# Scan with two heads transposed at once and grams in two banks; feed-forward in by a step of Strassen, its output in DRAM

## Chip, cores and metric

One core of one Trainium2 chip. The metric is the device time in microseconds (us) of one execution, median of three runs.

## What is computed

Two blocks on 1024 tokens of width 1024. The change touches the RWKV scan of the first and the gated feed-forward of the second:

```python
def step(s, inp):                       # per head: 8 heads of 64, two directions, 256 + 1024 tokens
    r_t, w_t, k_t, v_t, kk_t, b_t = inp
    sa = jnp.einsum('bhij,bhj->bhi', s, kk_t)
    s = s * w_t[:, :, None, :] - sa[..., None] * b_t[:, :, None, :] + v_t[..., None] * k_t[:, :, None, :]
    y = jnp.einsum('bhij,bhj->bhi', s, r_t) if emit else None
    return s, y
...
n2 = _rmsnorm(h, pre_ffn_gain[l])
gu = jnp.einsum('bsd,df->bsf', n2, w_ffn_in[l])          # 1024 x 1024 by 1024 x 5632
ff = jax.nn.silu(gu[..., :D_FF]) * gu[..., D_FF:]        # D_FF = 2816
ff = jnp.einsum('bsf,fd->bsd', ff, w_ffn_out[l])
```

## The kernel before

The stages run one after another. The scan takes 20 chunks of 64 tokens, both directions side by side; heads lie in two halves of the partitions, so its products are pairs of 64x64 pieces. In each chunk the scaled fields are turned by products with the identity, grams are formed, a triangular matrix is inverted in steps that go from TensorE to ScalarE or VectorE and back, and meanwhile the state and output of the chunk before are formed. Feed-forward in multiplies 22 tiles of gate and up weights by the whole x, each value split into a high and a low part with three products; two sets of four PSUM banks alternate, and its output stays in SBUF. Feed-forward out reads it from there.

Of the kernel before, what the change touches and what calls it, by code (L numbers as in the profile page):

```python
# [13 lines left out]
P = 128  # L14
# [1435 lines left out]
def rwkv_scan_stage(nc, ap, ident, FE, Y):  # L1450

    NP2 = HEADS // 2
    with Stage(nc, "scan") as st:
        tri = st.sb("tri", [P, 4, P])
        masks = st.sb("masks", [P, 10, C])
        one = st.sb("one", [P, 1])
# [29 lines left out]
            "step_a", "step_b", "power", "r_out", "ss_out", "tt_out", "w_mm", "w_out", "u_mm", "u_out", "s_mm", "ys_mm", "y_out", "s_sum", "s_out",  # L1486
# [30 lines left out]
        with nc.Block() as block:  # L1517
# [30 lines left out]
            def _(pe):  # L1548
# [4 lines left out]

                def sums(n, d):
                    s, b, f = e[d], bank[d], F[d][n % 3]
                    pe.wait_ge(s[f"loaded{n % 3}_"], 64 * (n // 3 + 1))
                    if n:
                        pe.wait_ge(s["g_out"], n)
                    for hb in HALF:
                        pe.matmul(b[0][hb, 0:256], tri[hb, 2 * d, hb], flat(f[hb, 3, :, :]), start=True, stop=True)  # L1560
                    for h in range(NP2):
                        mm = pairs(b[0], 256 + h, 1, f[:, 3, h, :], one[:, :])
                    mm.then_inc(s["sums"], 1)

                def turn(n, d):
                    s, b = e[d], bank[d]
                    for to, left, need in ((1, qk[d][n % 2], 2), (2, qa[d], 4)):
                        pe.wait_ge(s["scaled"], 4 * n + need)
                        if n:
                            if to == 1:  # L1570
                                pe.wait_ge(s["power"], 5 * n)
                            else:
                                pe.wait_ge(s["tt_out"], n)
                        for x in range(2):
                            for h in range(NP2):
                                for hb in HALF:
                                    mm = pe.matmul(b[to][hb, x * 256 + h * C:x * 256 + (h + 1) * C], left[hb, x, h, :], ident[hb, hb], start=True, stop=True)
                        mm.then_inc(s["turned"], 1)

                def grams(n, d):  # L1580
                    s, b = e[d], bank[d]
# [3 lines left out]
                    for x, to in ((1, 2), (0, 0)):  # L1585
                        for h in range(NP2):
                            mm = pairs(b[to], h * P, P, KB[d][:, x, h, :], AR[d][n % 2][:, h, :, :].rearrange("p x t -> p (x t)"))
                        mm.then_inc(s["grams"], 1)

                def step(n, k, ds=(0, 1)):  # L1590
                    for d in ds:
# [23 lines left out]
                        if k in B_AT:  # L1615
                            if k == 2:
                                pe.wait_ge(s["ga"], n + 1)
# [7 lines left out]
                def mix_w(n):  # L1625
                    for d in range(2):
                        s, b = e[d], bank[d]
# [5 lines left out]
                        for h in range(NP2):  # L1633
                            pairs(b[3], h * C, C, AR[d][n % 2][:, h, 0, :], S[d][n % 2][:, h, :], True, False)
                            mm = pairs(b[3], h * C, C, GK[d][n % 2][:, h, 0, :], F[d][n % 3][:, 1, h, :], False, True)
                        mm.then_inc(s["w_mm"], 1)

                def mix_u(n):
                    for d in range(2):
# [3 lines left out]
                        for h in range(NP2):  # L1643
                            mm = pairs(b[3], 256 + h * C, C, TT[d][n % 2][:, h, :], Wm[d][:, h, :])
                        mm.then_inc(s["u_mm"], 1)

                def mix_s(n):
                    for d in range(2):
                        s, b, f = e[d], bank[d], F[d][n % 3]
                        pe.wait_ge(s["u_out"], n + 1)  # L1650
                        for h in range(NP2):
                            pairs(b[3], 256 + h * C, C, qk[d][n % 2][:, 0, h, :], f[:, 1, h, :], True, False)
                            mm = pairs(b[3], 256 + h * C, C, qk[d][n % 2][:, 1, h, :], Un[d][:, h, :], False, True)
                        mm.then_inc(s["s_mm"], 1)

                def mix_y(n, d, h):
                    s, b = e[d], bank[d]
                    if h == 0:
                        pe.wait_ge(s["s_out"], n + 1)
                        pe.wait_ge(s["gr"], n + 1)  # L1660
                    pairs(b[3], h * C, C, AR[d][n % 2][:, h, 1, :], S[d][n % 2][:, h, :], True, False)
                    pairs(b[3], h * C, C, GK[d][n % 2][:, h, 1, :], F[d][n % 3][:, 1, h, :], False, False)
                    mm = pairs(b[3], h * C, C, GR[d][n % 2][:, h, :], Un[d][:, h, :], False, True)
# [3 lines left out]
                pieces = {0: ((0, 0), (0, 1), (0, 2), (0, 3)), 2: ((1, 0),), 4: ((1, 1),), 5: ((1, 2),), 6: ((1, 3),)}  # L1667
# [3 lines left out]
                pe.wait_ge(cleared, 5)  # L1671
                for d in range(2):
                    sums(0, d)
                for n in range(NCH + 1):
# [25 lines left out]
            def _(act):  # L1700
# [23 lines left out]
                def gram_out(n):  # L1724
                    for x, to, done in ((1, GA, "ga"), (0, GB, "g_out")):
                        for d in range(2):
                            s = e[d]
                            act.wait_ge(s["grams"], 2 * n + 2 - x)
# [4 lines left out]
                            nc.scalar.copy(to[d][:, :, :, :], bank[d][2 * x][:, :].rearrange("p (h x t) -> p h x t", x=2, t=C)).then_inc(s[done], 1)  # L1733
# [41 lines left out]
            def _(pool):  # L1775
# [12 lines left out]
                pool.wait_ge(cleared, 5)  # L1788
                for d in range(2):
                    shift(0, d)  # L1790
                for n in range(NCH):
                    for d in range(2):
                        s = e[d]
                        pool.wait_ge(s["ga"], n + 1)
# [8 lines left out]
                    for d in range(2):  # L1803
                        s = e[d]
                        pool.wait_ge(s["g_out"], n + 1)
# [15 lines left out]
            def _(dve):  # L1821
                dve.memset(one[:, :], 1.0).then_inc(cleared, 1)
# [1383 lines left out]
def ffn_in_stage(nc, ap, xT, hT, begun, idle=0):  # L3206
# [3 lines left out]
    turns = FF // P // 2  # L3210
    wv = ffn_in_weights(ap)
    with Stage(nc, "ffi") as st:
        w = [begun.tile[:, u, :, :] for u in range(2)]
        wh = [st.sb(f"wh{u}", [P, KT, P], F32R) for u in range(2)]
        wl = [st.sb(f"wl{u}", [P, KT, P], F32R) for u in range(2)]
        g = st.sb("g", [P, LAT])
        acc = [[st.ps(f"acc{b}{i}") for i in range(4)] for b in range(2)]
        w_in = begun.landed
        high_out, low_out, summed = ([st.sem(f"{n}{u}") for u in range(2)] for n in ("high_out", "low_out", "summed"))
        silu, done = st.sem("silu"), st.sem("done")  # L3220

        def tiles(eng, tile):

            with eng.Fori(0, turns - 1) as j:
                tile(j * 2, 0, (j, 1))
                tile(j * 2 + 1, 1, (j + 1, 0))
            tile(2 * turns - 2, 0, (turns - 1, 1))
            tile(2 * turns - 1, 1, None)

        with nc.Block() as block:  # L3230
            @block.sync
            def _(sp):
                def tile(t, b, following):
                    if following is not None:
                        for u in range(2):
                            sp.wait_ge(low_out[u], t + 1)
                            sp.dma_start(w[u][:, :, :], wv[following[0], following[1], u]).then_inc(w_in[u], 16)

                tiles(sp, tile)

            @block.tensor
            def _(pe):
                pe.sem_inc(done, 2)
                run_idle(pe, acc[0][0][:, :], xT[0][:, 0, 0:P], xT[0][:, 0, 0:512], idle)

                def tile(t, b, following):
                    pe.wait_ge(done, t + 1)
                    for u in range(2):
                        pe.wait_ge(low_out[u], t + 1)
                        for h in range(2):  # L3250
                            for k in range(KT):
                                for n, (v, x) in enumerate(((wh, 0), (wh, 1), (wl, 0))):
                                    mm = pe.matmul(acc[b][2 * u + h][:, :], v[u][:, k, :], xT[x][:, k, h * 512:(h + 1) * 512],  # L3253
                                                   start=(k == 0 and n == 0), stop=(k == KT - 1 and n == 2))
                        mm.then_inc(summed[u], 1)

                tiles(pe, tile)
                if idle:
                    pe.wait_ge(done, 2 * turns + 1)
                    run_idle(pe, acc[0][0][:, :], xT[0][:, 0, 0:P], xT[0][:, 0, 0:512], 6)  # L3260

            @block.scalar
            def _(act):
                def split(t, u):
                    act.wait_ge(w_in[u], t * 16 + 16)
                    nc.scalar.copy(wh[u][:, :, :], w[u][:, :, :]).then_inc(high_out[u], 1)  # L3266

                for u in range(2):
                    split(0, u)

                def tile(t, b, following):
                    act.wait_ge(summed[0], t + 1)
                    if following is not None:
                        split(t + 1, 0)
                    act.wait_ge(done, t + 2)
                    for h in range(2):
                        nc.scalar.activation(g[:, h * 512:(h + 1) * 512], acc[b][h][:, :], ACT.Silu).then_inc(silu, 1)
                    if following is not None:
                        act.wait_ge(summed[1], t + 1)
                        split(t + 1, 1)  # L3280

                tiles(act, tile)

            @block.vector
            def _(dve):
                def split(t, u):
                    dve.wait_ge(high_out[u], t + 1)
# [343 lines left out]
```

## Time and profile before

| | us |
|---|---|
| median of 3 runs (range) | 4226.48 (4226.01 to 4226.91) |
| profiled execution | 4228.34 |
| its span | 4226.5 |
| TensorE busy | 3827.8 (91%) |
| VectorE, ScalarE, GpSimd busy | 1771.8, 1455.8, 744.2 |
| first to last copy of the scan's A and R (40, two a chunk) | 1816.7 to 2361.3 |
| first to last product of feed-forward in | 3480.7 to 3960.2 |
| first product of feed-forward out | 3966.7 |

Busy time is the union over the span; matmuls overlap, so the mean of one is longer than its share of the busy time. One float32 product shows as two records on TensorE in the scan.

### The profile page before, as it was taken

The page shows a single profiled execution, that of the slowest core. Times are in us where ns is not written, and L with a number is a line of the kernel's source. Part 1 is how long each engine was busy: PE and PEld are TensorE (multiplying, and loading weights), DVE is VectorE, ACT ScalarE, POOL GpSimd, SP SyncE. Part 2 cuts the span into 40 slices and gives each one's busy share as a digit, 9 for nine tenths or more (in the row PEclk, how much of TensorE's full clock was granted, in tenths as well). Part 3 has the DMA queues.
Part 4 walks back from the last instruction along what each step waited for, and adds up shares of the span by engine and source line. Part 5 has one row for each costly group of instructions (what it writes and reads, how often), then busy time and mean ns, then how long its engine had stood idle before and what let it go on. Part 6 is the DMA issues. An engine that isn't in the chain of part 4 may idle for free. (4 is left out here: it accounts for less than half of the span.)

```text
span 4226.5 us, 84112 instructions
## 1 busy us (share of the span) xinstructions
PE 3827.8 (91%) x35254; PEld 3287.2 (78%) x35254; DVE 1771.8 (42%) x3238; ACT 1455.8 (34%) x3111; POOL 744.2 (18%) x599
## 2 busy tenths in 40 slices
PE   8999989999899987589999879798968889999998
PEld 2789988777789986288999648678957778888886
DVE  3323345555543123845555468663124451111234
ACT  2211167555541111733333350052126652121133
POOL 0000065110100085134334351110003100000001
PEclk9999999999999998799999879899988999999999
DMA  9223363120522376632222341142245321111121
GB/s 356 73 84 113 104 134 77 26 48 8 193 87 95 98 230 202 272 83 58 73 67 64 92 167 40 55 174 77 98 171 127 116 104 45 50 49 45 38 94 72
DMA packets 295485, 439.64 MB, mean 104 GB/s; under 512 B 77053, under 2 KB 216861, under 8 KB 290841
## 3 DMA queue, kind: packets, MB, share of 16 engines
q1 hardware_dynamic: 294850, 429.59, 32.2%
q8 instruction: 261, 4.28, 0.4%
q10 hardware_dynamic: 288, 5.07, 0.3%
q14 instruction: 86, 0.70, 0.1%
HBM read 315.63 MB, written 123.93 MB: 104 GB/s over the span
## 5 line engine op out<-in xcount | busy, mean ns | idle before, releaser
L416 PE MATMUL g_acc<-g_wh,l_x_high 128*128 128x320 f32 (+5 forms) x1824 | 590.2, 324 | 12.3 <-DVE g_o L464 7.6
L416 PE MATMUL g_acc<-g_wh,l_x_low 128*128 128x320 f32 (+5 forms) x1824 | 588.4, 323 | 0.0
L416 PE MATMUL g_acc<-g_wl,l_x_high 128*128 128x320 f32 (+5 forms) x1824 | 588.3, 323 | 0.0
L416 PEld LDWEIGHTS g_acc<-g_wh,l_x_high 128*128 128x128 f32 x1824 | 345.2, 189 | 19.6 <-DVE g_o L464 7.9
L416 PEld LDWEIGHTS g_acc<-g_wl,l_x_high 128*128 128x128 f32 x1824 | 345.6, 189 | 2.7
L416 PEld LDWEIGHTS g_acc<-g_wh,l_x_low 128*128 128x128 f32 x1824 | 344.9, 189 | 2.3
L440 ACT COPY g_o<-g_acc 128x320 f32<-128x320 f32 (+6 forms) x120 | 54.6, 455 | 768.7 <-PE g_acc L416 745.7
L464 DVE COPY g_o<-g_acc 128x320 f32<-128x320 f32 (+6 forms) x120 | 62.5, 523 | 574.1 <-PE g_acc L416 543.6
L3253 PE MATMUL ffi_acc<-l4a_x_high,ffi_wh 128*128 128x512 f32 x704 | 274.2, 390 | 0.0
L3253 PE MATMUL ffi_acc<-l4a_x_low,ffi_wh 128*128 128x512 f32 x704 | 274.1, 389 | 0.0
L3253 PE MATMUL ffi_acc<-l4a_x_high,ffi_wl 128*128 128x512 f32 x704 | 273.9, 389 | 0.0
L54 DVE TENSOR_TENSOR ffi_wl<-l4a_first_w,ffi_wh 128x1024 fp32r<-128x1024 f32 x44 | 53.8, 1225 | 385.7 <-ACT ffi_wh L3266 385.7
L3473 POOL TENSOR_TENSOR g_x<-g_x,g_o 128x512 f32<-128x512 f32 x8 | 11.1, 1396 | 910.1 <-ACT g_o L3411 910.0
L860 POOL TENSOR_TENSOR na_bias<-na_table,na_mask 128x640 f32<-128x640 f32 x40 | 60.9, 1552 | 538.4 <-DMA na_mask<-in_window_mask 537.8
L3253 PEld LDWEIGHTS ffi_acc<-l4a_x_high,ffi_wh 128*128 128x128 f32 x704 | 132.3, 188 | 27.9 <-issue 0.5
L3253 PEld LDWEIGHTS ffi_acc<-l4a_x_high,ffi_wl 128*128 128x128 f32 x704 | 132.3, 188 | 27.7
L3253 PEld LDWEIGHTS ffi_acc<-l4a_x_low,ffi_wh 128*128 128x128 f32 x704 | 132.3, 188 | 27.3
L3266 ACT CAST ffi_wh<-l4a_first_w 128x1024 fp32r<-128x1024 f32 x44 | 46.3, 1054 | 269.0 <-PE ffi_acc L3253 266.0
L3386 PE MATMUL g_acc<-g_wh,g_hh 128*128 128x512 f32 x352 | 137.0, 389 | 1.7 <-DVE g_wl L54 1.7
L2094 POOL TENSOR_TENSOR g_cu<-g_cu,g_ctaps 128x1536 f32<-128x1536 f32 x24 | 85.5, 3563 | 299.8 <-DMA g_cu<-s_U 299.6
L3386 PE MATMUL g_acc<-g_wl,g_hh 128*128 128x512 f32 x352 | 136.9, 389 | 0.0
L3386 PE MATMUL g_acc<-g_wh,g_hl 128*128 128x512 f32 x352 | 136.9, 389 | 0.0
(523 smaller groups left out, 9154.2 us busy)
## 6 DMA issues: line engine op xcount, KB each, us to landing
scan_F<-s_FE SPq DMA_DIRECT2D x160, 192.0 KB, 3.9
s_FE<-feat_f SPq DMA_DIRECT2D x10, 2304.0 KB, 7.8
l4a_first_w<-in_w_ffn_in SPq DMA_DIRECT2D x44, 512.0 KB, 3.8
g_cu<-s_U SPq DMA_DIRECT2D x24, 768.0 KB, 5.2
pj_o<-s_O SPq DMA_DIRECT2D x26, 512.0 KB, 4.4
front_w<-in_attn_ada_w SPq DMA_DIRECT2D x8, 1536.0 KB, 10.8
front_w<-in_rec_ada_w SPq DMA_DIRECT2D x8, 1536.0 KB, 12.4
g_wr<-in_w_ffn_out SPq DMA_DIRECT2D x44, 256.0 KB, 2.8
```

Source lines behind the costliest of these rows:

```text
L54: return eng.tensor_tensor(to, src, hi.bitcast(F32), ALU.subtract)
L416: mm = pe.matmul(acc[r][:, 0:it["n"]], left, right, start=(k == 0 and q == 0), stop=(k == kt - 1 and q == 2))
L440: nc.scalar.copy(o[r][:, 0:it["n"]], acc[r][:, 0:it["n"]]).then_inc(emptied[r], 1)
L464: dve.tensor_copy(o[r][:, 0:it["n"]], acc[r][:, 0:it["n"]]).then_inc(emptied[r], 1)
L860: pool.tensor_tensor(bias[h % 2][:, c, CTX:SMAX], table[h % 2][:, off * HD:off * HD + 640], mask[:, c, :], ALU.add).then_inc(bias_ready, 1)
L2094: link(pool.tensor_tensor(u[:, :, :], u[:, :, :], self.taps[c % 2][:, :, :], ALU.mult))
L3253: mm = pe.matmul(acc[b][2 * u + h][:, :], v[u][:, k, :], xT[x][:, k, h * 512:(h + 1) * 512], start=(k == 0 and n == 0), stop=(k == KT - 1 ...
L3266: nc.scalar.copy(wh[u][:, :, :], w[u][:, :, :]).then_inc(high_out[u], 1)
L3386: mm = pe.matmul(acc[m][:, :], a[s][:, m * P:(m + 1) * P], v[s][:, :], start=(place == "first" and i == 0), stop=(place == "last" and i == 2))
L3473: pool.tensor_tensor(x[m][:, 0, :], x[m][:, 0, :], o[m][:, 0, :], ALU.add).then_inc(out_a, 1)
```

## The change

In the scan one transpose turns two heads at once, after which a head's channels lie in the half given by its parity; `own` heads have tokens and channels in the same half, `cross` heads in different halves. Grams of the two kinds go to two banks, and the products that join tokens and channels run own and cross in turn, with waits between. In feed-forward in tiles 0 and 1 are multiplied as before, the other 20 by seven half-size products with sums of weights and of x; the output is stored to DRAM, and feed-forward out loads it again in both halves.

```diff
+                own = [(b, 2 * j + b) for j in range(NP2 // 2) for b in range(2)]
+                cross = [(b, 2 * j + 1 - b) for j in range(NP2 // 2) for b in range(2)]
+
+                def tok(b, h):
+                    return HALF[b], slice(h * C, (h + 1) * C), h
+
+                def chan(b, h):
+                    g = h - h % 2 + b
+                    return HALF[h % 2], slice(256 + g * C, 256 + (g + 1) * C), g
+
+                def slot(b, h):
+                    return h // 2 + 2 * (h % 2 != b)
...
-                    for hb in HALF:
-                        pe.matmul(b[0][hb, 0:256], tri[hb, 2 * d, hb], flat(f[hb, 3, :, :]), start=True, stop=True)
-                    for h in range(NP2):
-                        mm = pairs(b[0], 256 + h, 1, f[:, 3, h, :], one[:, :])
+                        pe.wait_ge(s["g_out"], 2 * n)
+                    pe.matmul(b[0][:, 0:256], tri[:, 2 * d, :], flat(f[:, 3, :, :]), start=True, stop=True)
+                    for j in range(NP2 // 2):
+                        mm = pe.matmul(b[0][:, 256 + 2 * j:258 + 2 * j], flat(f[:, 3, 2 * j:2 * j + 2, :]), side[:, :], start=True, stop=True)
...
-                            for h in range(NP2):
-                                for hb in HALF:
-                                    mm = pe.matmul(b[to][hb, x * 256 + h * C:x * 256 + (h + 1) * C], left[hb, x, h, :], ident[hb, hb], start=True, stop=True)
+                            for j in range(NP2 // 2):
+                                mm = pe.transpose(b[to][:, x * 256 + j * P:x * 256 + (j + 1) * P], flat(left[:, x, 2 * j:2 * j + 2, :]), ident[:, :])
...
-                    for x, to in ((1, 2), (0, 0)):
-                        for h in range(NP2):
-                            mm = pairs(b[to], h * P, P, KB[d][:, x, h, :], AR[d][n % 2][:, h, :, :].rearrange("p x t -> p (x t)"))
-                        mm.then_inc(s["grams"], 1)
+                    for x in (1, 0):
+                        for j in range(2):
+                            for to, some in ((bank[d][2], own), (bank[d][0], cross)):
+                                for b, h in some[2 * j:2 * j + 2]:
+                                    ch, _, g = chan(b, h)
+                                    at = (1 - x) * 256 + j * P
+                                    mm = pe.matmul(to[HALF[b], at:at + P], KB[d][ch, x, g, :], AR[d][n % 2][ch, g, :, :].rearrange("p x t -> p (x t)"), start=True, stop=True)
+                    mm.then_inc(s["grams"], 2)
...
-                        for h in range(NP2):
-                            pairs(b[3], h * C, C, AR[d][n % 2][:, h, 0, :], S[d][n % 2][:, h, :], True, False)
-                            mm = pairs(b[3], h * C, C, GK[d][n % 2][:, h, 0, :], F[d][n % 3][:, 1, h, :], False, True)
+                        for b, h in cross:
+                            t, to, _ = tok(b, h)
+                            pe.matmul(b3[t, to], gk[t, slot(b, h), 0, :], f[t, 1, h, :], start=(h < 2), stop=False)
+                        for b, h in own:
+                            t, to, _ = tok(b, h)
+                            pe.matmul(b3[t, to], ar[t, chan(b, h)[2], 0, :], st0[t, chan(b, h)[2], :], start=False, stop=False)
+                        for b, h in own:
+                            t, to, _ = tok(b, h)
+                            mm = pe.matmul(b3[t, to], gk[t, slot(b, h), 0, :], f[t, 1, h, :], start=False, stop=False)
+                        mm.then_inc(s["w_half"], 1)
+                    for d in range(2):
+                        s, b3, ar, st0 = e[d], bank[d][3], AR[d][n % 2], S[d][n % 2]
+                        pe.wait_ge(s["w_half"], n + 1)
+                        for b, h in cross:
+                            t, to, _ = tok(b, h)
+                            ch, _, g = chan(b, h)
+                            mm = pe.matmul(b3[t, to], ar[ch, g, 0, :], st0[ch, g, :], start=False, stop=(h >= 2))
                         mm.then_inc(s["w_mm"], 1)
...
+                def mix_s(n, d, some):
+                    s, b3, f = e[d], bank[d][3], F[d][n % 3]
+                    pe.wait_ge(s["u_out"] if some is own else s["s_half"], n + 1)
+                    for i in (0, 2):
+                        for b, h in some[i:i + 2]:
+                            ch, to, _ = chan(b, h)
+                            pe.matmul(b3[ch, to], qk[d][n % 2][HALF[b], 0, h, :], f[HALF[b], 1, h, :], start=True, stop=False)
+                        for b, h in some[i:i + 2]:
+                            ch, to, _ = chan(b, h)
+                            mm = pe.matmul(b3[ch, to], qk[d][n % 2][HALF[b], 1, h, :], Un[d][HALF[b], h, :], start=False, stop=True)
+                    mm.then_inc(s["s_half"] if some is own else s["s_mm"], 1)
...
+                def mix_y(n, d):
+                    s, b3, ar, st0 = e[d], bank[d][3], AR[d][n % 2], S[d][n % 2]
+                    pe.wait_ge(s["s_out"], n + 1)
+                    pe.wait_ge(s["gr"], n + 1)
+                    for b, h in cross:
+                        t, to, _ = tok(b, h)
+                        ch, _, g = chan(b, h)
+                        mm = pe.matmul(b3[t, to], ar[ch, g, 1, :], st0[ch, g, :], start=(h < 2), stop=False)
+                    mm.then_inc(s["y_half"], 1)
...
+                        pe.wait_ge(s["y_half"], n - CCH + 1)
...
-                        mix_s(n - 1)
+                        mix_s(n - 1, 0, own)
+                        mix_s(n - 1, 1, own)
                     if n < NCH:
                         grams(n, 1)
+                    if n:
+                        mix_s(n - 1, 0, cross)
+                        mix_s(n - 1, 1, cross)
                     for k in range(8):
                         if n < NCH and k < 2:
                             step(n, 1, (k,))
                         elif n < NCH:
                             step(n, k)
+                        if n and emits(n - 1) and k == 0:
+                            mix_y(n - 1, 0)
+                            mix_y(n - 1, 1)
                         for d, h in pieces.get(k, ()):
                             if n and emits(n - 1):
-                                mix_y(n - 1, d, h)
+                                mix_y_rest(n - 1, d, h)
...
-                            nc.scalar.copy(to[d][:, :, :, :], bank[d][2 * x][:, :].rearrange("p (h x t) -> p h x t", x=2, t=C)).then_inc(s[done], 1)
+                            for i, b in enumerate((2, 0)):
+                                nc.scalar.copy(to[d][:, 2 * i:2 * i + 2, :, :], bank[d][b][:, (1 - x) * 256:(2 - x) * 256].rearrange("p (h x t) -> p h x t", x=2, t=C)).then_inc(s[done], 1)
...
+PLAIN = 2
+
+PLACES = {"A11": 0, "A12": 1, "A21": 2, "S1": 2, "A22": 3, "S2": 4, "S3": 5, "S4": 6}
+
+PRODUCTS = (("A11", (0, 0), 0), ("S1", "T1", 1), ("S2", "T2", 2), ("A12", (1, 0), 0), ("S4", (1, 1), 1), ("S3", "T3", 3), ("A22", "T4", 2))
+SUMS = ("T1", "T2", "T4", "T3")
...
+                def tile(t):
+                    seen = set()
+                    for name, x, b in PRODUCTS:
+                        place = PLACES[name]
+                        pe.wait_ge(low_out[place], preps(t, place))
+                        if name == "A12":
+                            pe.wait_ge(p1_out, t - PLAIN + 1)
+                        if name == "S4":
+                            pe.wait_ge(p5_out, t - PLAIN + 1)
+                        if name == "A22":
+                            pe.wait_ge(u2_out, t - PLAIN + 1)
+                        if type(x) is str:
+                            if t == PLAIN:
+                                pe.wait_ge(t_ready, SUMS.index(x) + 1)
+                            hi, lo = th[x], tl[x]
+                        else:
+                            hi, lo = part(xT[0], *x), part(xT[1], *x)
+                        multiply(acc[t % 2][b][:, :], place, hi, lo, True, True).then_inc(product, 1)
+
+                for t in range(tiles):
+                    if t >= 2:
+                        pe.wait_ge(done, t - 1)
+                    (plain_tile if plain(t) else tile)(t)
...
+                def split(t, name):
+                    place = PLACES[name]
+                    for i in range(2):
+                        act.wait_ge(w_in[i], 16 * (t + 1))
+                    if uses(t, place):
+                        act.wait_ge(product, uses(t, place))
+                    if name[0] == "S":
+                        act.wait_ge(ws_out, 4 * (t - PLAIN) + int(name[1]))
+                    nc.scalar.copy(wh[:, place, :, :], raw(name)).then_inc(high_out[place], 1)
+
+                def total(i):
+                    act.wait_ge(seq, (3, 5, 7, 10)[i])
+                    nc.scalar.copy(th[SUMS[i]][:, :, :], mix[:, :, :]).then_inc(t_high, 1)
...
+                def weight_sums(t):
+                    for i in range(2):
+                        dve.wait_ge(w_in[i], 16 * (t + 1))
+                    n = 4 * (t - PLAIN)
+                    s1, s2, s3, s4 = (ws[:, i, :, :] for i in range(4))
+                    dve.tensor_tensor(s1, raw("A21"), raw("A22"), ALU.add).then_inc(ws_out, 1)
+                    dve.wait_ge(ws_out, n + 1)
+                    dve.tensor_tensor(s2, s1, raw("A11"), ALU.subtract).then_inc(ws_out, 1)
+                    dve.tensor_tensor(s3, raw("A11"), raw("A21"), ALU.subtract).then_inc(ws_out, 1)
+                    dve.wait_ge(ws_out, n + 2)
+                    dve.tensor_tensor(s4, raw("A12"), s2, ALU.subtract).then_inc(ws_out, 1)
...
+                def total(i):
+                    (h11, l11), (h12, l12), (h21, l21), (h22, l22) = (x_of(k, n) for k in range(2) for n in range(2))
+                    a = mix[:, :, :]
+                    if i:
+                        dve.wait_ge(t_ready, i)
+                    steps = {"T1": ((h12, h11, ALU.subtract), (a, l12, ALU.add), (a, l11, ALU.subtract)), "T2": ((h22, a, ALU.subtract), (a, l22, ALU.add)),
+                             "T4": ((a, h21, ALU.subtract), (a, l21, ALU.subtract)), "T3": ((h22, h12, ALU.subtract), (a, l22, ALU.add), (a, l12, ALU.subtract))}
+                    for left, right, op in steps[SUMS[i]]:
+                        link(dve.tensor_tensor(a, left, right, op))
+                    dve.wait_ge(t_high, i + 1)
+                    low(dve, tl[SUMS[i]][:, :, :], a, th[SUMS[i]][:, :, :]).then_inc(t_ready, 1)
...
+                    if more:
+                        weight_sums(t + 1)
+                        split(t + 1, "A11")
+                        split(t + 1, "S1")
+                    dve.wait_ge(product, before(t) + 3)
+                    dve.wait_ge(p1_out, x + 1)
+                    dve.wait_ge(done, t)
+                    dve.tensor_tensor(u, p1, own[2][:, :], ALU.add).then_inc(u2_out, 1)
+                    dve.wait_ge(u2_out, x + 1)
+                    dve.wait_ge(p5_out, x + 1)
+                    dve.tensor_tensor(p5, p5, u, ALU.add).then_inc(q_out, 1)
...
+                            sp.wait_ge(h_low, j * 2 + (half * kt + s + 1))
+                            sp.dma_start(hr[s][:, :], HT[2:].rearrange("(j s) p n -> s j p n", s=2)[s, j]).then_inc(h_in[s], 16)
...
+                    act.wait_ge(h_in[s], (n + (2 - s)) * 8)
+                    nc.scalar.copy(hh[s][:, :], hr[s][:, :]).then_inc(h_high, 1)
```

## Rows read from the trace of the kernel before

**Rows 1.** Groups of TensorE instructions by line, scan, 2015.8 to 2361.3 us.
```profile
L1551 PE MATMUL scan_bank<-scan_AR,scan_KB 64*64 64x128 f32 x772 | 47.5, 269 | 0.0
...
L1577 PE MATMUL scan_bank<-main_ident,scan_qa 64*64 64x64 f32 x768 | 28.1, 219 | 3.2 <-issue 3.2
L1577 PE MATMUL scan_bank<-main_ident,scan_qk 64*64 64x64 f32 x768 | 27.3, 218 | 1.4 <-issue 1.4
...
L1551 PE MATMUL scan_bank<-scan_one,scan_F 64*64 64x1 f32 x384 | 13.9, 189 | 0.0
```

**Rows 2.** Windows view, scan and feed-forward in: length, busy by engine, clock.
```profile
core 0: us, PE busy (x) PEld busy (x) DVE busy (x) ACT busy (x) POOL busy (x), PEclk, DMA share, GB/s
...
1928.00:2361.30 433.30, 415.24 (x12533) 401.89 (x12530) 219.91 (x541) 156.59 (x419) 164.00 (x210) 1.00 0.26 63
...
3480.70:3960.80 480.10, 480.10 (x2117) 397.52 (x2117) 78.14 (x86) 92.68 (x106) 0.00 (x0) 1.00 0.16 46
```

**Rows 3.** Groups of VectorE instructions by line, 3478 to 4226 us.
```profile
L54 DVE TENSOR_TENSOR ffi_wl<-l4a_first_w,ffi_wh 128x1024 fp32r<-128x1024 f32 x44 | 53.8, 1225 | 385.7 <-ACT ffi_wh L3266 385.7
...
L3301 DVE TENSOR_TENSOR l_hT<-ffi_g,ffi_acc 128x512 f32 x40 | 25.5, 680 | 0.0
```

More of the change, by code:

```diff
@@ L1455, in rwkv_scan_stage @@
         masks = st.sb("masks", [P, 10, C])
-        one = st.sb("one", [P, 1])
+        side = st.sb("side", [P, 2])
         unit = st.sb("unit", [P, C])
@@ L1821, in _ @@
             def _(dve):
-                dve.memset(one[:, :], 1.0).then_inc(cleared, 1)
+                dve.memset(side[:, :], 0.0).then_inc(cleared, 1)
+                dve.wait_ge(cleared, 1)
+                for b in range(2):
+                    dve.memset(side[HALF[b], b:b + 1], 1.0).then_inc(cleared, 1)
                 for d in range(2):
@@ L3213, in ffn_in_stage @@
         w = [begun.tile[:, u, :, :] for u in range(2)]
-        wh = [st.sb(f"wh{u}", [P, KT, P], F32R) for u in range(2)]
-        wl = [st.sb(f"wl{u}", [P, KT, P], F32R) for u in range(2)]
+        wh = st.sb("wh", [P, 7, K2, P], F32R)
+        wl = st.sb("wl", [P, 7, K2, P], F32R)
+        ws = st.sb("ws", [P, 4, K2, P])
+        th = {n: st.sb(f"th_{n}", [P, K2, N2], F32R) for n in SUMS}
+        tl = {n: st.sb(f"tl_{n}", [P, K2, N2], F32R) for n in SUMS}
+        mix = st.sb("mix", [P, 4, N2])
@@ L3216, in ffn_in_stage @@
+        p1, p5, u, c12 = (mix[:, i, :] for i in range(4))
+        c2 = st.sb("c2", [P, N2])
         g = st.sb("g", [P, LAT])
+        h = [st.sb(f"h{b}", [P, LAT]) for b in range(2)]
         acc = [[st.ps(f"acc{b}{i}") for i in range(4)] for b in range(2)]
         w_in = begun.landed
[L3219 to L3228, printed above, removed]
+        names = ("ws_out", "product", "p1_out", "p5_out", "u2_out", "q_out", "c11_out", "u3_out", "c12_out", "c2_out", "silu", "done", "t_high", "t_ready", "seq")
@@ new lines, in ffn_in_stage, with plain, blocks @@
+        ws_out, product, p1_out, p5_out, u2_out, q_out, c11_out, u3_out, c12_out, c2_out, silu, done, t_high, t_ready, seq = (st.sem(n) for n in names)
+        stored = [st.sem(f"stored{b}") for b in range(2)]
+        high_out = [st.sem(f"high_out{i}") for i in range(7)]
+        low_out = [st.sem(f"low_out{i}") for i in range(7)]
+        def plain(t):
+            return t < PLAIN
+        def blocks(t):
+            return ("A11", "A12", "A21", "A22") if plain(t) else tuple(p[0] for p in PRODUCTS)
@@ new lines, in before, with uses, preps @@
+        def before(t):
+            return sum(2 if plain(i) else 7 for i in range(t))
+        def uses(t, place):
+            last = 0
+            for i in range(t):
+                for n, name in enumerate(blocks(i)):
+                    if PLACES[name] == place:
+                        last = before(i) + (n // 2 + 1 if plain(i) else n + 1)
+            return last
+        def preps(t, place):
+            return sum(any(PLACES[name] == place for name in blocks(i)) for i in range(t + 1))
@@ L3232, in _ @@
             def _(sp):
[L3233 to L3239, printed above, removed]
+                for t in range(1, tiles):
+                    for name in blocks(t - 1):
+                        sp.wait_ge(low_out[PLACES[name]], preps(t - 1, PLACES[name]))
+                    for i in range(2):
+                        sp.dma_start(w[i], wv[t // 2, t % 2, i]).then_inc(w_in[i], 16)
+                    if t >= 2:
+                        sp.wait_ge(done, t - 1)
+                        sp.dma_start(HT[t - 2], h[t % 2][:, :]).then_inc(stored[t % 2], 16)
@@ L3241, in _ @@
+                for t in (tiles - 2, tiles - 1):
+                    sp.wait_ge(done, t + 1)
+                    sp.dma_start(HT[t], h[t % 2][:, :]).then_inc(stored[t % 2], 16)
+                for b in range(2):
+                    sp.wait_ge(stored[b], 16 * (tiles // 2))
             @block.tensor
             def _(pe):
-                pe.sem_inc(done, 2)
                 run_idle(pe, acc[0][0][:, :], xT[0][:, 0, 0:P], xT[0][:, 0, 0:512], idle)
[L3246 to L3255, printed above, removed]
@@ L3257, in _, with multiply, plain_tile @@
-                tiles(pe, tile)
+                def multiply(to, place, hi, lo, first, last):
+                    for k in range(K2):
+                        for n, (v, x) in enumerate(((wh, hi), (wh, lo), (wl, hi))):
+                            mm = pe.matmul(to, v[:, place, k, :], x[:, k, :], start=(first and k == 0 and n == 0), stop=(last and k == K2 - 1 and n == 2))
+                    return mm
+                def plain_tile(t):
+                    for i in range(2):
+                        for k in range(2):
+                            pe.wait_ge(low_out[2 * i + k], preps(t, 2 * i + k))
+                        for n in range(2):
+                            for k in range(2):
+                                mm = multiply(acc[t % 2][2 * i + n][:, :], 2 * i + k, part(xT[0], k, n), part(xT[1], k, n), k == 0, k == 1)
+                        mm.then_inc(product, 1)
@@ L3262, in _ @@
             @block.scalar
             def _(act):
[L3264 to L3280, printed above, removed]
@@ L3282, in _ @@
-                tiles(act, tile)
+                def split(t, name):
+                    place = PLACES[name]
+                    for i in range(2):
+                        act.wait_ge(w_in[i], 16 * (t + 1))
+                    if uses(t, place):
+                        act.wait_ge(product, uses(t, place))
+                    if name[0] == "S":
+                        act.wait_ge(ws_out, 4 * (t - PLAIN) + int(name[1]))
+                    nc.scalar.copy(wh[:, place, :, :], raw(name)).then_inc(high_out[place], 1)
@@ new lines, in total, with silus @@
+                def total(i):
+                    act.wait_ge(seq, (3, 5, 7, 10)[i])
+                    nc.scalar.copy(th[SUMS[i]][:, :, :], mix[:, :, :]).then_inc(t_high, 1)
+                def silus(t, n, of):
+                    nc.scalar.activation(g[:, n * N2:(n + 1) * N2], of, ACT.Silu).then_inc(silu, 1)
+                for name in blocks(0):
+                    split(0, name)
+                total(0)
+                total(1)
+                for t in range(tiles):
+                    more = t + 1 < tiles
+                    if plain(t):
+                        for name in blocks(t + 1):
+                            if name in ("A22", "S3") and t + 1 == PLAIN:
+                                continue
+                            split(t + 1, name)
+                        if t + 1 == PLAIN:
+                            total(2)
+                            total(3)
+                            split(t + 1, "S3")
+                            split(t + 1, "A22")
+                        act.wait_ge(product, before(t) + 1)
+                        if t:
+                            act.wait_ge(done, t)
+                        for n in range(2):
+                            silus(t, n, acc[t % 2][n][:, :])
+                        continue
+                    if t == PLAIN:
+                        act.wait_ge(t_ready, 4)
+                    act.wait_ge(product, before(t) + 1)
+                    nc.scalar.copy(p1, acc[t % 2][0][:, :]).then_inc(p1_out, 1)
+                    if more:
+                        split(t + 1, "A11")
+                    act.wait_ge(product, before(t) + 2)
+                    if t > PLAIN:
+                        act.wait_ge(c2_out, 2 * (t - PLAIN))
+                    nc.scalar.copy(p5, acc[t % 2][1][:, :]).then_inc(p5_out, 1)
+                    if more:
+                        split(t + 1, "S1")
+                        split(t + 1, "S2")
+                    act.wait_ge(c11_out, t - PLAIN + 1)
+                    act.wait_ge(done, t)
+                    silus(t, 0, p1)
+                    if more:
+                        split(t + 1, "A12")
+                        split(t + 1, "S4")
+                    act.wait_ge(c12_out, t - PLAIN + 1)
+                    silus(t, 1, c12)
+                    if more:
+                        split(t + 1, "S3")
+                        split(t + 1, "A22")
@@ L3305, in _, with split @@
-                tiles(dve, tile)
-def ffn_out_stage(nc, w, gain, hT, H2, out, idle=0):
+                def split(t, name):
+                    place = PLACES[name]
+                    dve.wait_ge(high_out[place], preps(t, place))
+                    low(dve, wl[:, place, :, :], raw(name), wh[:, place, :, :]).then_inc(low_out[place], 1)
+                def weight_sums(t):
+                    for i in range(2):
+                        dve.wait_ge(w_in[i], 16 * (t + 1))
[7 more added lines that the diff above has]
+                    dve.tensor_tensor(s4, raw("A12"), s2, ALU.subtract).then_inc(ws_out, 1)
@@ L3312, in ffn_out_stage @@
+def ffn_out_stage(nc, ident, w, gain, HT, H2, out, idle=0):
     kt = FF // P
@@ L3315, in ffn_out_stage @@
         wr = [st.sb(f"wr{s}", [P, 512]) for s in range(2)]
+        hr = [st.sb(f"hr{s}", [P, LAT]) for s in range(2)]
         wh = [st.sb(f"wh{s}", [P, 512], F32R) for s in range(2)]
@@ L3328, in ffn_out_stage @@
         w_in = [st.sem(f"w_in{s}") for s in range(2)]
+        h_in = [st.sem(f"h_in{s}") for s in range(2)]
         x_in = [st.sem(f"x_in{r}") for r in range(LT)]
@@ L3578, in build @@
                               z_out=lambda m: rows(H2)[m], following=begun, idle=IDLE * 22)
[L3579 to L3581 removed]
+                ffn_in_stage(nc, ap, xT, HT, begun, idle=IDLE * 5)
+            ffn_out_stage(nc, ident, ap["w_ffn_out_2"][0], ap["post_ffn_gain_2"][0], HT, H2, out[0], idle=IDLE * 10)
 def edge_places():
```

148 lines of the change are left out of this document (95 added, 53 removed).

## Prediction

> TensorE bounds both places. In the scan it runs nearly without a gap, 415.2 of 433.3 us busy at full clock [rows 2]; twelve chunks there hold 345.5 us, 28.8 us a chunk, in about 10,080 TensorE records, 34 ns each. In feed-forward in it is busy for all 480.1 us, 227 ns a product [rows 2].
>
> Scan, per chunk: the turns cost (28.1+27.3)/12 = 4.6 us. They become 16 transposes in place of 128 records; at the pace of the 128-column grams, twice 61 ns because two of those ran side by side, that is about 1.9 us, so 2.7 us go. The column sums cost 13.9/12 = 1.2 us and lose about 0.8. The grams cost 47.5/12 = 4.0 us [rows 1]; with own and cross pieces in two banks I expect about 1.2 of it back. Against this stand three new waits of TensorE on its own results per direction and smaller copies with a longer chain to the first step, about 1 us. Net 3.7 us, times 20 chunks: 74 us.
>
> Feed-forward in: twenty tiles run 84 products for 96, 240 x 0.227 = 54 us. The sums of x are one-time work: fourteen VectorE operations of 2048 elements, each about twice the 1.2 us row [rows 3], plus four casts. Half of that lies behind the second plain tile, and the fourth product waits for it: about 23 us of TensorE idle, and 2 more of low clock. Afterwards VectorE has twenty operations of 0.68 us, 13.7 us, under a 19 us tile [rows 3], so TensorE stays fed. Storing the last tile and reading it back adds 6 us before feed-forward out. Net 23 us.
>
> Sum: 4226 - 74 - 23 = 4129 us.
>
> Slower happens most readily if the scan's chunk is bound by its chain of dependent steps and the new waits lengthen it by 2.5 us: +50 - 23, some 4253 us.
>
> I predict 4130 us, range 4080 to 4180; faster by over 0.2% 0.91, within 0.2% 0.02, slower 0.07.

## The result, and the profile after

The changed kernel takes 4162.81 us (median of 4 runs, 4153.47 to 4166.93) against 4226.24 (4225.99 to 4226.91): ratio 0.9847, 95% interval 0.9831 to 0.9862, 64 us less. The profiled execution took 4163.54 us, with a span of 4161.8. By stage, from the first and last starts that the traces show:

| | before | after | difference, us |
|---|---|---|---|
| up to the scan's first copy of A and R | 1816.7 | 1811.6 | -5.1 |
| first to last copy of A and R | 544.6 | 504.9 | -39.7 |
| from there to the first product of feed-forward in | 1119.4 | 1121.3 | +1.9 |
| feed-forward in, first product to the idle products behind it | 479.5 | 449.2 | -30.3 |
| from there to the first product of feed-forward out | 6.6 | 12.5 | +5.9 |
| from there to the end of the span | 259.7 | 262.3 | +2.6 |

A and R are the scaled fields that ScalarE copies out of PSUM once a chunk and direction, so their copies mark the chunks. Feed-forward gives about 22 us, the stretch up to it about 43. The page of the kernel after (parts 1 and 4, first lines):

```profile
span 4161.8 us, 78814 instructions
...
PE 3726.6 (90%) x32214; PEld 3183.5 (76%) x32214; DVE 1986.2 (48%) x3578; ACT 1507.0 (36%) x3320; POOL 748.9 (18%) x599
...
issue 3%; PE 3%; POOL 0%; DMA 0%; DVE 0%; ACT 0%; POOLq 0%; SPq 0%; DVEq 0%
```

The windows view of the kernel after, for the stretches that answer to [rows 2]:

```profile
1918.00:2316.50 398.50, 375.51 (x10410) 352.69 (x10412) 225.37 (x541) 161.62 (x479) 167.06 (x210) 1.00 0.28 68
3437.70:3887.30 449.60, 429.81 (x1873) 354.66 (x1874) 285.21 (x422) 137.52 (x234) 0.00 (x0) 0.97 0.24 74
```

In the scan TensorE is a little less full, 375.5 of 398.5 us (94%, before 96%). In feed-forward in it is no longer gapless: 20 us idle, and a mean granted clock of 0.97. TensorE's waits in feed-forward in (what it waited for: us, times, longest) show one long gap:

```profile
PE ffi_acc L3354 <- ACT ffi_mix L3437: 16.1, 1, 16.1
PE ffi_acc L3354 <- ACT ffi_mix L3443: 3.1, 1, 3.1
PE ffi_acc L3354 <- DVE ffi_wl L54: 1.3, 2, 0.7
```

L3437 copies the first product of tile 2 out of PSUM; it stands behind the sums of x in ScalarE's order. The second half of those sums starts on VectorE at 3485.65 us. Shortly ahead of that VectorE had stood idle for 10 us behind a weight cast of ScalarE, which itself waited for a product of tile 1 (timelines of both engines):

```profile
3482.58 1.14 ACT L3403 CAST ffi_wh<-ffi_ws 128x512 fp32r<-128x512 f32 x2 [10.31 <-PE ffi_acc L3354]
...
3483.23 1.29 DVE L54 TENSOR_TENSOR ffi_wl<-ffi_ws,ffi_wh 128x512 fp32r<-128x512 f32 x2 [10.24 <-ACT ffi_wh L3403]
...
3485.65 2.28 DVE L3491 TENSOR_TENSOR ffi_mix<-ffi_mix,l4a_x_high 128x2048 f32<-128x2048 f32 x1
```

VectorE's groups by line answer to [rows 3]: the sums of x take 2.3 us an operation, and an operation of 512 elements costs 0.68 us, as before.

```profile
L54 DVE TENSOR_TENSOR ffi_wl<-ffi_ws,ffi_wh 128x512 fp32r<-128x512 f32 x80 | 54.6, 684 | 10.2 <-ACT ffi_wh L3403 10.2
...
L3491 DVE TENSOR_TENSOR ffi_mix<-ffi_mix,l4a_x_low 128x2048 f32<-128x2048 f32 x6 | 13.7, 2292 | 0.2
...
L54 DVE TENSOR_TENSOR ffi_tl_T<-ffi_mix,ffi_th_T 128x2048 fp32r<-128x2048 f32 x4 | 9.2, 2292 | 8.2 <-ACT ffi_th_T L3407 8.2
```

Where the scan's gain comes from is best read from one chunk with output. The timeline of TensorE (start, us, line, operation) before shows two turns of one direction, its grams and its sums:

```profile
2099.83 1.10 PE L1577 MATMUL scan_bank<-main_ident,scan_qk 64*64 64x64 f32 x32
2100.77 1.10 PE L1577 MATMUL scan_bank<-main_ident,scan_qa 64*64 64x64 f32 x32
2101.70 1.92 PE L1551 MATMUL scan_bank<-scan_AR,scan_KB 64*64 64x128 f32 x32
2103.45 0.28 PE L1551 MATMUL scan_bank<-scan_F,scan_qk 64*64 64x64 f32 x4
...
2112.38 0.60 PE L1560 MATMUL scan_bank<-scan_F,scan_tri 64*64 64x256 f32 x4
2112.81 0.58 PE L1551 MATMUL scan_bank<-scan_one,scan_F 64*64 64x1 f32 x16
2113.25 0.66 PE L1551 MATMUL scan_bank<-scan_M,scan_SS 64*64 64x64 f32 x16
```

The same after:

```profile
2102.32 0.66 PE L1592 MATMUL scan_bank<-main_ident,scan_qk 128*128 128x128 f32 x4
2102.81 0.60 PE L1592 MATMUL scan_bank<-main_ident,scan_qa 128*128 128x128 f32 x4
2103.34 1.10 PE L1606 MATMUL scan_bank<-scan_AR,scan_KB 64*64 64x128 f32 x32
2104.26 0.28 PE L1687 MATMUL scan_bank<-scan_F,scan_qk 64*64 64x64 f32 x4
...
2107.69 0.68 PE L1551 MATMUL scan_bank<-scan_mid,scan_SS 64*64 64x64 f32 x16 [0.58 <-POOL scan_mid L1842]
2108.56 0.45 PE L1700 MATMUL scan_bank<-scan_S,scan_AR 64*64 64x64 f32 x8 [0.20 <-DVE scan_S L1937]
2109.43 0.27 PE L1700 MATMUL scan_bank<-scan_S,scan_AR 64*64 64x64 f32 x2 [0.42 <-DVE scan_S L1937]
...
2113.49 0.70 PE L1576 MATMUL scan_bank<-scan_F,scan_tri 128*128 128x256 f32 x2
2114.02 0.50 PE L1578 MATMUL scan_bank<-scan_side,scan_F 128*128 128x2 f32 x4
2114.45 0.68 PE L1551 MATMUL scan_bank<-scan_M,scan_SS 64*64 64x64 f32 x16
```

From start to next start: the two turns go from 1.87 to 1.02 us, the grams from 1.75 to 0.92, the sums from 0.87 to 0.96. For both directions that is -1.7, -1.7 and +0.2 us, 3.2 us less work of TensorE. But a chunk shrinks only from 28.66 to 26.57 us (544.6 and 504.9 over 19 steps): about 1.1 us comes back. The first step of the first direction waits for GpSimd, and the cross products of the output twice for the state from VectorE. Of TensorE's waits from 1925 to 2310 us, these are the ones on GpSimd and on the state, first line before, then after:

```profile
PE scan_bank L1551 <- POOL scan_mid L1785: 5.7, 13, 1.7
...
PE scan_bank L1551 <- POOL scan_mid L1842: 9.6, 15, 1.7
PE scan_bank L1700 <- DVE scan_S L1937: 8.6, 28, 0.4
```

So the wait for GpSimd is an old one that grew, and the wait for the state is new. TensorE's idle time in a chunk grew only from 1.2 to 1.5 us by the windows. The trace counts a wait from the end of the last product, though, and not from the time at which the next could have started: in this chunk the first step starts 0.86 us after the four records ahead of it, with 0.58 us counted as idle, while the fours ahead of those start 0.12 us apart.

### The profile page after: what moved, and what is told of

It is laid out like the page before. It is cut to its first block and busy times, and to the rows that moved or that the text cites. A ratio compares the mean times of both kernels' runs of the same rounds, so it can differ in the third digit from the quotient of the medians.

```text
span 4161.8 us, 78814 instructions
## 1 busy us (share of the span) xinstructions
PE 3726.6 (90%) x32214; PEld 3183.5 (76%) x32214; DVE 1986.2 (48%) x3578; ACT 1507.0 (36%) x3320; POOL 748.9 (18%) x599
## 5 line engine op out<-in xcount | busy, mean ns | idle before, releaser
L440 ACT COPY g_o<-g_acc 128x320 f32<-128x320 f32 (+6 forms) x120 | 54.5, 454 | 767.9 <-PE g_acc L416 726.2
L54 DVE TENSOR_TENSOR g_wl<-g_w,g_wh 128x768 fp32r<-128x768 f32 (+4 forms) x88 | 79.2, 959 | 127.0 <-ACT g_wh L430 126.8
L3354 PE MATMUL ffi_acc<-l4a_x_high,ffi_wh 128*128 128x512 f32 x304 | 120.4, 396 | 20.4 <-ACT ffi_mix L3437 16.1
L54 DVE TENSOR_TENSOR g_hl<-g_hr,g_hh 128x1024 fp32r<-128x1024 f32 x44 | 53.9, 1225 | 155.6 <-ACT g_hh L3661 155.6
L3354 PE MATMUL ffi_acc<-ffi_th_T,ffi_wh 128*128 128x512 f32 x320 | 124.7, 390 | 0.0
L3354 PE MATMUL ffi_acc<-ffi_tl_T,ffi_wh 128*128 128x512 f32 x320 | 124.7, 390 | 0.0
L3354 PE MATMUL ffi_acc<-ffi_th_T,ffi_wl 128*128 128x512 f32 x320 | 124.5, 389 | 0.0
L1025 ACT COPY gqa_probT<-gqa_pt 128x512 f32<-128x512 f32 x144 | 74.8, 565 | 125.9 <-PE gqa_pt L952 125.9
L3354 PE MATMUL ffi_acc<-l4a_x_low,ffi_wh 128*128 128x512 f32 x304 | 119.9, 394 | 0.0
```

The costliest lines, as they stand in the source:

```text
L54: return eng.tensor_tensor(to, src, hi.bitcast(F32), ALU.subtract)
L440: nc.scalar.copy(o[r][:, 0:it["n"]], acc[r][:, 0:it["n"]]).then_inc(emptied[r], 1)
L1025: nc.scalar.copy(probT[w % 2][:, tl[0]:tl[-1] + 1, :], pt[n % NPT][:, 0:len(tl) * P].rearrange("p (b t) -> p b t", t=P)).then_inc(turned, 1)
L3354: mm = pe.matmul(to, v[:, place, k, :], x[:, k, :], start=(first and k == 0 and n == 0), stop=(last and k == K2 - 1 and n == 2))
```

## The experiments

Two theories for what comes back. One: the cross half of the state product now lies behind the second direction's grams, so VectorE's state update is exposed. Other: GpSimd's masked parts now pace the first steps of the inversion. These are three operations of 0.73 us for each direction, one direction after the other: the grams under the mask nearest the diagonal, the start of the inverse (R) made from that, and the grams under the middle mask. The spans below are from the first to the last copy of A and R, 504.9 us in the changed kernel.

**The scan alone.** The kernel before with the changed scan and nothing else of the change.

> The kernel before with the changed scan alone. By the stages of the two traces the scan gives 43 us of the 64: about 4183 us, and feed-forward with its way through DRAM the other 20. Rival, that the two halves act on each other (the clock, the transfers): more than 8 us away from 4183 us.

Measured: 4187.80 us against 4228.14 on the same chip, ratio 0.9914 (0.9897 to 0.9930). The span is 505.2 us, within 0.3 us of the 504.9 beside the changed feed-forward, so the two halves do not act on each other there. The scan gives 0.86%, about 36 us (30 to 44 by the interval), of the 65 (0.9847); its profiled execution is 43 us shorter than the one before, as the stages had it. The rest, 0.67% or 28 us, is put down to feed-forward by difference, within the intervals of the 22 that the traces show; feed-forward was not run alone.

**Grams of one kind after the other.**

```diff
-                    for x in (1, 0):
-                        for j in range(2):
-                            for to, some in ((bank[d][2], own), (bank[d][0], cross)):
+                    for to, some in ((bank[d][2], own), (bank[d][0], cross)):
+                        for x in (1, 0):
+                            for j in range(2):
```

> The changed kernel, all own grams of a direction ahead of all its cross grams, same two banks, same number of records. If the grams are cheaper because own and cross pieces run four at a time, 32 records go back from 0.92 to about 1.75 us and the kernel to 4163 + 18 to 33, 4181 to 4196 us. If they are cheaper for another reason, or are off the path, 32 records stay at 0.92 us or the kernel stays within 5 us of 4163.

Measured: 4172.79 us, ratio 0.9875 (0.9859 to 0.9892), span 514.0. The first 26 records of a gram take 1.09 us:

```profile
2085.53 1.26 PE L1606 MATMUL scan_bank<-scan_AR,scan_KB 64*64 64x128 f32 x26
2086.62 0.28 PE L1606 MATMUL scan_bank<-scan_AR,scan_KB 64*64 64x128 f32 x2
```

That is 42 ns a record on average, between the 29 of the alternating order and the 55 of before. It is a mixture: the first ten records, own grams alone, start in pairs 0.109 us apart, as before, and then cross pieces begin beside the own ones that are left. So two banks without the alternation keep the old pace until the kinds meet. The order is worth part of the gain, not all of it as expected, and the kernel pays 9 us for it, 0.5 us a chunk. The last gram of a direction starts 1.3 us after its first, for 0.84 to 0.88 in the changed kernel, and the first step of the chunk, counted from that first gram, starts 0.47 us later. That is the loss of the first direction alone; the second direction's grams run while GpSimd works.

**Cross half of the state product first.**

```diff
+                    if n:
+                        mix_s(n - 1, 0, cross)
+                        mix_s(n - 1, 1, cross)
                     if n < NCH:
                         grams(n, 1)
-                    if n:
-                        mix_s(n - 1, 0, cross)
-                        mix_s(n - 1, 1, cross)
```

> The changed kernel, the cross half of the state product ahead of the second direction's grams, so that the state update has those 0.9 us to run. If the lost part of the scan's gain is TensorE waiting for the state update of VectorE, 0.9 us go in each of 16 chunks: about 4149 us. If the first step waits for GpSimd's three masks of both directions anyway (4.4 us from the grams' copy), the wait only moves there: 4159 to 4167 us.

Measured: 4172.69 us, ratio 0.9867 (0.9850 to 0.9884), span 512.8, 8 us longer. TensorE's waits, 1925 to 2310 us:

```profile
PE scan_bank L1551 <- POOL scan_mid L1842: 19.0, 30, 2.0
PE scan_bank L1700 <- DVE scan_S L1937: 6.0, 14, 0.4
```

In the changed kernel these are 9.6 (15 times) and 8.6 (28 times). The first direction's wait for the state is gone; but now the second direction's grams, and with them GpSimd's turn, come 0.9 us later, and both directions wait for GpSimd. The kernel is slower than either expectation allowed. The theory that the state update alone costs the time falls.

**One masked part on VectorE.**

```diff
-                        level(n, d, 1, mid)
+                    dve.wait_ge(s["ga"], 2 * n + 2)
+                    dve.tensor_tensor(mid[d][:, :, :], GA[d][:, :, 0, :], lev(d, 1), ALU.mult).then_inc(s["mids"], 1)
```

> The changed kernel, the second of the three masked parts made by VectorE in place of GpSimd, so that GpSimd has four operations and not six ahead of the second direction's first step, 2.9 for 4.4 us. If GpSimd's chain holds the shortened chunk, about 1 us goes in each of 20 chunks: about 4143 us, and the wait of the first step for this part is gone. If the state update holds it, 4159 to 4167 us, and the wait for the state stays or grows.

Measured: 4186.03 us, ratio 0.9908 (0.9892 to 0.9925), span 525.6, 21 us longer: a miss. VectorE's groups in this kernel, 1925 to 2310 us:

```profile
L1939 DVE TENSOR_TENSOR scan_S<-scan_S,scan_eT 128x256 f32<-128x256 f32 x28 | 20.3, 724 | 1.0
L1926 DVE TENSOR_TENSOR scan_mid<-scan_GA,scan_masks 128x256 f32<-128x256 f32 x27 | 18.8, 694 | 20.2 <-ACT scan_GA L1791 20.2
```

The wait for GpSimd's part is gone, and the waits for VectorE's turned R and state grew from 3.5 and 8.6 us to 17.8 and 13.4. The moved operation took 0.69 us, hardly less than on GpSimd, and stands in VectorE's order ahead of the turn of R and the state update. This run does not decide between the theories, since it loads the one to relieve the other.

**One masked part left out.** GpSimd makes the part nearest the diagonal in the first chunk only; later chunks reuse it. This leaves out part of the computation.

```diff
-                        pool.tensor_tensor(near[d][:, :, :], GA[d][:, :, 0, :], lev(d, 0), ALU.mult).then_inc(s["parts"], 1)
-                        pool.wait_ge(s["parts"], 4 * n + 1)
+                        if n == 0:
+                            pool.tensor_tensor(near[d][:, :, :], GA[d][:, :, 0, :], lev(d, 0), ALU.mult).then_inc(s["parts"], 1)
+                            pool.wait_ge(s["parts"], 1)
...
-near[d][:, :, :], ALU.subtract).then_inc(s["parts"], 1)
+near[d][:, :, :], ALU.subtract).then_inc(s["parts"], 2 if n else 1)
```

> The changed kernel, but GpSimd makes its first masked part only in the first chunk and later chunks reuse it, which leaves out one of its three operations of 0.73 us ahead of each direction's first step and adds nothing to another engine. If GpSimd's chain holds the first steps and, through them, the state update that VectorE makes behind them, 0.6 to 1.0 us go in a chunk: the scan's 505 us between its first and last copy of A and R become 485 to 493, the kernel 0.980 to 0.982 of the one before. If the state update is held by its own length alone, 501 to 506 us and 0.984 to 0.985.

Measured: 4155.31 us, ratio 0.9837 (0.9821 to 0.9853), span 495.8, 9 us shorter, 0.5 us a chunk: less than expected, more than the other theory allows. The total's interval overlaps that of the changed kernel; what follows rests on the span, which two kernels with the same scan repeated to 0.3 us, and on TensorE's waits:

```profile
PE scan_bank L1700 <- DVE scan_S L1938: 12.6, 28, 0.5
PE scan_bank L1551 <- DVE scan_SS L1920: 3.8, 15, 0.3
PE scan_bank L1551 <- issue: 0.4, 1, 0.4
PE scan_bank L1551 <- POOL scan_mid L1842: 0.2, 1, 0.2
```

The wait for GpSimd fell from 9.6 to 0.2 us, and nearly half of that came back as a wait for the state, 12.6 for 8.6. So both chains hold the chunk: with one relieved, the other takes up part of the time.

**Turns by products.** The joint turns as products with the identity in place of transposes.

```diff
-                                mm = pe.transpose(b[to][:, x * 256 + j * P:x * 256 + (j + 1) * P], flat(left[:, x, 2 * j:2 * j + 2, :]), ident[:, :])
+                                mm = pe.matmul(b[to][:, x * 256 + j * P:x * 256 + (j + 1) * P], flat(left[:, x, 2 * j:2 * j + 2, :]), ident[:, :], start=True, stop=True)
```

> The changed kernel, the joint turns of two heads made by products with the identity, as before, and no longer by transposes: 32 full-size records a chunk for 16. If the turns are cheaper because a transpose is one record, the four turns of a chunk go from 2.1 to about 4.2 us, more than the 3.7 before, the scan's 505 us become 535 to 545, the kernel 0.992 to 0.994 of the one before. If they are cheaper because one full-size piece does the work of several, most of the gain stays: under 515 us, under 0.987.

Measured: 4201.04 us, ratio 0.9941 (0.9924 to 0.9958), span 539.9, 35 us longer, as expected if it is the single record of a transpose that saves. TensorE's timeline, one direction:

```profile
2096.13 1.16 PE L1592 MATMUL scan_bank<-main_ident,scan_qk 128*128 128x128 f32 x8
2097.12 1.06 PE L1592 MATMUL scan_bank<-main_ident,scan_qa 128*128 128x128 f32 x8
```

Eight records take 0.99 us where four took 0.5, and 32 small ones before 0.94. Turning two heads at once saves nothing on TensorE by itself; it makes room for the one-record transpose.

## Why the prediction was right in its direction and range, and where the scan's step failed

The kernel became 64 us faster, from 4226.2 to 4162.8; forecast were 96, 4130 with a range of 4080 to 4180. The measured time lies inside the range, but on its slow side, and one of the two halves was sized wrongly.

The main cause of the gain is less work on a TensorE that was 96% busy in the scan. Two things make it up: joint turns as single-record transposes, which took the four turns of a chunk from 3.7 to 2.1 us, and grams whose own and cross pieces alternate, 32 records in 0.92 us for 1.75. With the changed scan alone the kernel took 4187.8 us against 4228.1. With the joint turns made by products with the identity the scan's span, from the first to the last copy of A and R, went from 505 back to 540 us, near the 545 of the kernel before, so the transposes are worth 35 of its 40 us. With all own grams ahead of the cross grams it went to 514. The two shares need not add up, since each of them shortens a chunk that the other engines then hold.

**Feed-forward: the mechanism and the net size were right.** Forecast was 54 us of products saved, 25 of them lost while the sums of x are formed, 6 lost on the way through DRAM, net 23. The trace shows 30.3 us less in the stage: 54.5 saved, 20.5 of waits, of which 16.1 are the one wait of the fourth product of tile 2 for a copy that stands behind those sums, and by difference about 4 of slow clock behind it. There 22 products start 0.43 us apart or more, for 0.23 elsewhere. The granted clock was 0.62 from 3505.5 to 3520 us, most of it at the 1.2 GHz level, to which it had fallen while TensorE stood idle for those 16.1 us. The way to feed-forward out costs 5.9 us more, and feed-forward out itself 2.6, a term that the forecast did not have. Net 22. The 6 us through DRAM was forecast without a working, so that it came out is in part luck. What the forecast did not see is that the wait is not the length of the sums alone: VectorE stood idle for 10.2 us shortly ahead of their second half, behind a weight cast that waited for a product of tile 1. No run put the sums ahead of that cast, so how much of the 16.1 us is order stays open. That VectorE stays ahead in steady state held too: from 3540 us on TensorE has no gap.

**The scan: the direction was right, the size was not.** Forecast were 3.7 us a chunk, 74 in all; measured are 2.1 us a chunk, 40 us over 19 chunks. The step that failed is the sum of four terms: three were sized wrongly, and the fourth, the new waits, had its cause wrong:

- Turns: forecast 2.7 us less, measured 1.7. The 4.6 us before came from the groups' busy time, which counts a turn to the end of its last record (1.10 us), though the next product starts after 0.93; by the timeline it was 3.7. The transposes cost 2.1 us, not 1.9.
- Column sums: forecast 0.8 us less, measured 0.2 more. The count of records fell from 16 to 4 a direction, but four full-size records take the same 0.44 us as sixteen of 64x64, and the triangular sums went from 0.43 to 0.53.
- Grams: forecast 1.2 us less for own and cross pieces in two banks, measured 1.7. It is the alternation that gives it: with all own grams first, in the same two banks, the first ten records kept the old pace of 55 ns.
- New waits: forecast 1.0 us more; 1.1 is what the other terms leave, but for another reason than named, so that the sizes agree is luck. TensorE's waits on its own results show no idle time; by the late starts of the products behind them they cost some 0.3 us a chunk. The first step of a chunk waits for GpSimd's masked parts, as it did before (9.6 us in 385, before 5.7), and the output's cross products wait for the state update of VectorE (8.6 us, before none). With one masked part left out the scan's span fell from 505 to 496 us and the wait for GpSimd from 9.6 to 0.2 us; nearly half of it came back as a wait for the state, from 8.6 to 12.6. With the cross half of the state product moved ahead, the wait for the state fell to 6.0, the wait for GpSimd doubled to 19.0, and the span rose to 513. So neither chain alone holds the chunk once 3.2 us of TensorE's work are gone.

What stays open is how much of that second wait is the slowing of VectorE by GpSimd (below) and how much the length of the update itself; no run separated them. An estimate from the trace: the two scalings of the state take 0.48 us a chunk longer than before (0.665 us for 0.425, twice), and the wait for the state is 0.59 us a chunk (8.6 us over 14.5 chunks), so the slowing could be most of it. No run relieved the state update without delaying another engine.

The side on which the time could have ended slower, a chunk bound by dependent steps and 2.5 us longer, did not come. Its first half did: TensorE came to wait for the steps of other engines, only after most of the gain was taken.

## What to carry to other kernels

Price a reshaped product by its record and its size, not by the count of records: here a full-size record of 128 columns cost 0.11 us, about as much as four of 64x64, and only the transposes, one record where the product has two, and the grams in which four 64x64 pieces alternate gained. Take such prices from the timeline, start to next start, since a group's busy time counts each product to its end, while the next one already runs. When the fullest engine gets shorter work, look at once for the next chain in the same loop; a cure that loads another engine of the same chain, as the masked part moved to VectorE did (+21 us), can cost more than the wait. The same holds for one-time work: look at what stands ahead of it in its engine's order, not only at its length.

## What the runs showed of the hardware that had not been expected

VectorE and GpSimd slow each other when their operations coincide. VectorE's scaling of the state by its decay, two operands from SBUF, took 0.425 us on average before and 0.665 after, with nothing changed in it. VectorE's group before (first fence, 1928 to 2361 us) and after (second fence, 1918 to 2316 us):

```profile
L1877 DVE TENSOR_TENSOR scan_S<-scan_S,scan_eT 128x256 f32<-128x256 f32 x30 | 12.7, 425 | 1.0
```

```profile
L1937 DVE TENSOR_TENSOR scan_S<-scan_S,scan_eT 128x256 f32<-128x256 f32 x30 | 20.0, 665 | 1.0
```

Before, GpSimd stood idle for 1.3 us between the directions, and the state update fell into that gap; after, GpSimd works through, and its middle masked part goes from 0.728 to 0.818 us on average. In one chunk after, the scaling that took 0.42 us before took 0.83 where one of GpSimd's operations overlapped it:

```profile
2107.49 0.73 POOL L1852 TENSOR_TENSOR scan_near<-scan_GA,scan_masks 128x256 f32<-128x256 f32 x1
...
2107.67 0.83 DVE L1937 TENSOR_TENSOR scan_S<-scan_S,scan_eT 128x256 f32<-128x256 f32 x1
```

With the cross half of the state product moved ahead, which shifts the two against each other, the scaling took 0.466 us and GpSimd's first masked part 0.820 for 0.728: the other engine then paid. The Trainium skill, SBUF — State Buffer, section "SBUF: two separate sides", calls the port pair that the two engines share "an exclusive lock, not a bandwidth split", taken for a whole instruction, by VectorE also when it has two SBUF inputs and GpSimd's operation reads SBUF. The traces agree with that rule.

Grams of 64x64 by 128 columns took 55 ns a record in pairs into one bank and 29 with own and cross alternating in two banks. With own before cross, in the same two banks, they started at 55 ns and came to 42 on average as the kinds began to overlap. The Trainium skill, TensorEngine Tiling (Array Packing), section "Available Configurations", lists four tiles for 64x64 pieces. The step from 55 to 29 ns agrees with four at work where two were; no run here had four at work in one bank.

A transpose of 128x128 float32 took 0.125 us, start to next start in runs of four, and the product with the identity 0.25, two records for one. The Trainium skill, TensorE: Matmul & The Clock Gate, section "Terms", calls its transpose mode 4 times faster for float32. Against this product the runs here show twice.
